# A hybrid attention layer on one core: opening by half tiles, input splits in an idle buffer, and SBUF placement at round addresses

## The edit

It has three parts.

The opening: the first `gdn` unit is moved ahead of the small unit. x is loaded, squared, scaled and turned in halves of a tile (128 tokens by 1024). The gain is loaded as one row, spread over the partitions by four matrix products with `ones`, and applied together with the scale, into the new buffer `xg`. The loads of the first four weight chunks are issued before those of the tables, and the tables are turned behind the third chunk.

The split inputs: from the second pair of rows on, the output and down projections read their split input from `xnT`, whose former content is no longer needed there. Four larger splits serve the output projection, whose loop is now unrolled on TensorE. In the down projection a ring of three pairs is used, with one split for two k-tiles.

The placement: the first buffer starts at a multiple of 2048 bytes and the arena at a multiple of 1024, and the small tables are padded to 64 bytes instead of 32.

```diff
-UNITS = [("small", 0, 0)]
-UNITS += [("gdn", GDN_QKV + 256 * g, g) for g in range(12)]
+UNITS = [("gdn", GDN_QKV, 0), ("small", 0, 0)]
+UNITS += [("gdn", GDN_QKV + 256 * g, g) for g in range(1, 12)]
...
+SMALL = 4
...
+MIXED = ((2, 6), (6, 10), (10, 14), (14, 16))
+RING = 3
+DOWN_ROUNDS = (FKT // 2 - 1) // RING
+assert DOWN_ROUNDS * RING == FKT // 2 - 1
...
-        cursor = [nc.sbuf_base + (-nc.sbuf_base) % 64]
+        cursor = [nc.sbuf_base + (-nc.sbuf_base) % 2048]
 
         def small(name, shape, dt=F32):
             n = 4
             for s in shape[1:]:
                 n *= s
             at = cursor[0]
-            cursor[0] += n + (-n) % 32
+            cursor[0] += n + (-n) % 64
...
+        start_b = small("start_b", [P, NT])
+        arena = cursor[0] + (-cursor[0]) % 1024
...
+        xg = part("xg", 4, [P, NT, D])
+        g_row = part("g_row", 2, [1, D])
...
-        acc = part("acc", 26, [P, 2, SEQ], skip=2080)
-        vT = part("vT", 27, [P, 2, SEQ], skip=32)
+        acc = part("acc", 26, [P, 2, SEQ], skip=2112)
+        vT = part("vT", 27, [P, 2, SEQ], skip=64)
...
-        feat = part("feat", 27, [P, SEQ], skip=32)
+        feat = part("feat", 27, [P, SEQ], skip=64)
...
+        FIRST = ((0, 0), (1, 0), (0, 1), (1, 1))
+
+        def g_bank(b):
+
+            return ps[:, 6 + b if b < 2 else b, :]
+
+        def first_bank(tt, half):
+
+            return {(0, 0): 4, (1, 0): 0, (0, 1): 6, (1, 1): 4}[tt, half]
+
+        def turned_first(tt, half):
+
+            return (xnT[:, 8 * half:8 * half + 8, tt * P:tt * P + P], xnT[:, 8 * half:8 * half + 8, SEQ + tt * P:SEQ + tt * P + P],
+                    ps[:, first_bank(tt, half):first_bank(tt, half) + 2, :].rearrange("p b (k d) -> p (b k) d", d=P))
...
-            for tt in range(NT):
-                sp.dma_start(x_in[:, tt, :], xf[:, tt, :]).then_inc(x_loaded[tt], 16)
+            sp.dma_start(g_row[:, :], norm_mix_g).then_inc(S["g_loaded"], 16)
+
+            def load_x(tt):
+
+                for half in range(2):
+                    cols_ = slice(CHUNK * half, CHUNK * half + CHUNK)
+                    sp.dma_start(x_in[:, tt, cols_], xf[:, tt, cols_]).then_inc(x_loaded[2 * tt + half], 16)
...
+            load_x(0)
+            load_x(1)
+            for c in range(SLOTS):
+                load_first(c)
...
-            def row_chunk(c, it, first, tiles=(0, 1), free=None):
-
-                s, k2, half = c % SLOTS, (c - N2) // 2 % 2, (c - N2) % 2
+            def row_chunk(c, it, x, first, tiles=(0, 1), free=None):
+
+                s, half = c % SLOTS, (c - N2) % 2
                 pe.wait_ge(lo_ready[s], c // SLOTS + 1 + it)
                 for tt in tiles:
                     if tt == tiles[1] and free is not None:
                         pe.wait_ge(*free)
                     for q in range(2):
-                        last = three(ps[:, 4 * tt + 2 * half + q, :], side[:, k2, :], tt, s,
+                        last = three(ps[:, 4 * tt + 2 * half + q, :], x, tt, s,
                                      512 * q, 512 * q + 512, first, False)
...
+            def turn_rows():
+
+                pe.wait_ge(S["rows_loaded"], 16 * 9)
+                for n, m in enumerate((82, 96, P, P, 8)):
+                    last = pe.transpose(ps[:, 4 + n // 4, (n % 4) * P:(n % 4) * P + m], rows[0:m, n, :], ident[0:m, 0:m])
+                last.then_inc(S["rows_turned"], 1)
+
             pe.wait_ge(S["consts"], 2)
-            pe.wait_ge(S["rows_loaded"], 16 * 9)
-            for n, m in enumerate((82, 96, P, P, 8)):
-                last = pe.transpose(ps[:, 4 + n // 4, (n % 4) * P:(n % 4) * P + m], rows[0:m, n, :], ident[0:m, 0:m])
-            last.then_inc(S["rows_turned"], 1)
-            for tt in range(NT):
-                pe.wait_ge(S["xs_ready"], tt + 1)
-                for q in range(4):
-                    if q == 2 and tt == 0:
-                        pe.wait_ge(S["cols_ready"], 1)
-                    for t in range(4):
-                        kt = 4 * q + t
-                        last = pe.transpose(ps[:, 2 * q + t // 2, (t % 2) * SEQ + tt * P:(t % 2) * SEQ + tt * P + P],
-                                            x_in[:, tt, kt * P:kt * P + P], ident[:, :])
-                    if tt == NT - 1:
-                        last.then_inc(S["xt_written"], 1)
+            pe.wait_ge(S["g_loaded"], 16)
+            for b in range(4):
+                mm(g_bank(b), ones[0:1, :], g_row[:, 512 * b:512 * b + 512]).then_inc(S["g_spread"], 1)
+
+            def turn_first(n):
+
+                tt, half = FIRST[n]
+                pe.wait_ge(S["xs_ready"], (1, 3, 3, 4)[n])
+                if n == 3:
+                    pe.wait_ge(xt_first[0], 1)
+                for t in range(8):
+                    kt = 8 * half + t
+                    last = pe.transpose(ps[:, first_bank(tt, half) + t // 4, (t % 4) * P:(t % 4) * P + P],
+                                        xg[:, tt, kt * P:kt * P + P], ident[:, :])
+                last.then_inc(S["xt_written"], 1)
+
+            for n in range(3):
+                turn_first(n)
...
+                    if c in (0, 2):
+                        for tt in range(NT):
+                            pe.wait_ge(xt_first[tt], c // 2 + 1)
...
+                if c == 0:
+                    turn_first(3)
+                if c == 2:
+                    turn_rows()
+                if c == SMALL + 1:
...
-            for j in range(4):
-                if j % 2 == 0:
-                    pe.wait_ge(S["side_ready"], j // 2 + 1)
-                row_chunk(N2 + j, 0, j < 2, (1, 0), (pair_read[1], 2 * (GROUPS // 2) + 1) if j == 0 else None)
-            with pe.Fori(0, KT // 2 - 2) as i:
-                for j in range(4):
-                    if j % 2 == 0:
-                        pe.wait_ge(S["side_ready"], i * 2 + (j // 2 + 3))
-                    row_chunk(N2 + 4 + j, i, False)
-            last_rows(N3 - 4, KT)
+            for j in range(2 * KT - 4):
+                if j in (0, 4, 12, 20):
+                    pe.wait_ge(S["side_ready"], (j + 4) // 8 + 1)
+                if j < 4:
+                    row_chunk(N2 + j, 0, side[:, j // 2, :], j < 2, (1, 0),
+                              (pair_read[1], 2 * (GROUPS // 2) + 1) if j == 0 else None)
+                else:
+                    row_chunk(N2 + j, 0, xnT[:, j // 2, :], False)
+            last_rows(N3 - 4, xnT[:, KT - 2:KT, :], 5)
...
+            def ring_round(i, n):
+                for j in range(n):
+                    if j % 4 == 0:
+                        pe.wait_ge(S["side_ready"], i * RING + (7 + j // 4))
+                    row_chunk(N4 + 4 + j, i * RING, xnT[:, j // 2, :], False)
+
+            with pe.Fori(0, DOWN_ROUNDS - 1) as i:
+                ring_round(i, 4 * RING)
+            ring_round(DOWN_ROUNDS - 1, 4 * RING - 4)
+            last_rows(N5 - 4, xnT[:, 2 * RING - 2:2 * RING, :], 6 + FKT // 2 - 1)
...
-            def turn_x_hi():
-
-                for q in range(4):
-                    act.wait_ge(S["xt_written"], q + 1)
-                    for t in range(4):
-                        kt = 4 * q + t
-                        last = f(xnT[:, kt, 0:SEQ], ps[:, 2 * q + t // 2, (t % 2) * SEQ:(t % 2) * SEQ + SEQ],
-                                 ACT.Identity, scale=cols[:, kt:kt + 1], bias=0.0)
-                    last.then_inc(S["xt_hi"], 1)
-                    if q < 3:
-                        split_hi(act, q + 1)
+            def first_sums(tt, half):
+
+                act.wait_ge(x_loaded[2 * tt + half], 16)
+                chain(f(x_sq[:, 0:CHUNK], x_in[:, tt, CHUNK * half:CHUNK * half + CHUNK], ACT.Square,
+                        accum_out=ss[:, 0, 2 * tt + half:2 * tt + half + 1]))
+                if half == 0:
+                    chain(f(start_b[:, tt:tt + 1], ss[:, 0, 2 * tt:2 * tt + 1], ACT.Identity, scale=1.0 / D, bias=eps_c[:, 0:1]))
+                else:
+                    f(rstd[:, 0, tt:tt + 1], ss[:, 0, 2 * tt + 1:2 * tt + 2], ACT.Sqrt, scale=1.0 / D,
+                      bias=start_b[:, tt:tt + 1]).then_inc(S["sums_ready"], 1)
+
+            def first_hi(n):
+
+                act.wait_ge(S["xt_written"], n + 1)
+                hi, _, src = turned_first(*FIRST[n])
+                f(hi, src, ACT.Copy).then_inc(S["xt_hi"], 1)
...
+            first_hi(0)
             split_hi(act, 0)
-            act.wait_ge(S["cols_ready"], 1)
-            turn_x_hi()
+            first_hi(1)
+            split_hi(act, 1)
+            first_hi(2)
+            split_hi(act, 2)
+            split_hi(act, 3)
+            first_hi(3)
...
+            def mixed_hi(n):
+
+                a, b = MIXED[n]
+                f(xnT[:, a:b, 0:SEQ], yT[:, a:b, :], ACT.Copy).then_inc(S["side_hi"], 1)
...
+            with act.Fori(0, DOWN_ROUNDS) as i:
+                for j in range(4 * RING):
+                    split_hi(act, N4 + SLOTS + j, i * RING)
+                    if j % 4 == 0:
```

(153 more changed lines are left out.)

92 lines of the change are left out of this document (42 added, 50 removed).

## What the kernel has to compute

```python
xn = rmsnorm(x, norm_mix_g)
p = split_cols(xn @ w_in)
# y_fox, y_gdn, y_ml: three mixers over columns of p
y = (gates[:, :, 0] * (y_fox @ w_fox_proj) + gates[:, :, 1] * (y_gdn @ w_gdn_proj)
     + gates[:, :, 2] * (y_ml @ w_ml_proj))
x = x + y.astype(x.dtype) @ w_out
xn = rmsnorm(x, norm_ffn_g)
hid = causal_dwconv(xn @ w_up, ffn_conv_w)
u, gt = hid[..., :D_FF], hid[..., D_FF:]
return rmsnorm(x + (jax.nn.silu(gt) * u) @ w_down, norm_final_g)
```

## Baseline

| what | us |
|---|---|
| median of three runs | 1897.83 (1894.27 to 1905.62) |
| the profiled execution: its own time | 1906.58 |
| its span | 1904.8 |
| TensorE busy | 1860.1 (98%) |
| VectorE busy | 1069.0 (56%) |
| ScalarE busy | 847.6 (44%) |
| GpSimd busy | 453.2 (24%) |
| TensorE waiting for what the profile names, longest entry | 10.1, DMA of `rows`, once |

### One profiled run, no edit

The page is one execution under the profiler, slowest core; times in us unless marked ns, Lnnn a source line. Parts: engine busy times, 40 slices in busy tenths (PEclk is TensorE's granted clock), DMA queues, the critical chain, the costliest instruction groups (busy, mean ns, idle before and its releaser), DMA issues.

```text
span 1904.8 us, 27440 instructions
## 1 busy us (share of the span) xinstructions
PE 1860.1 (98%) x10317; PEld 1593.4 (84%) x10317; DVE 1069.0 (56%) x1315; ACT 847.6 (44%) x1030; POOL 453.2 (24%) x241
## 2 busy tenths in 40 slices
PE   6999999999999999999999999999999999999997
PEld 5888899888877888888888778888888888888886
DVE  4766754355565675555555447666666666533334
ACT  5445443433553354444444454444444444444444
POOL 4212353212122122222222232222222222222223
PEclk9999999999999999999999999999999999999999
DMA  6555543444543456666667545665666656655553
GB/s 179 160 160 169 153 133 111 117 127 144 157 142 111 133 166 192 191 186 182 191 193 244 189 157 172 187 188 178 188 185 185 189 182 189 210 185 181 191 188 128
DMA packets 263139, 324.44 MB, mean 170 GB/s; under 512 B 16746, under 2 KB 230180, under 8 KB 262180
## 3 DMA queue, kind: packets, MB, share of 16 engines
q1 hardware_dynamic: 263076, 323.58, 55.7%
HBM read 321.44 MB, written 2.10 MB: 170 GB/s over the span
## 4 chain that ended last, share of the span: by engine, by line
PE 92%; DVE 3%; ACT 1%; issue 1%; POOL 1%; SPq 1%; DMA 0%; DVEq 0%; ACTq 0%; POOLq 0%
PE ps L518 91%; ACT w_hi L354 1%; DVE w_lo L359 1%; DVE xs L1665 0%; DVE acc L1493 0%; DMA raw<-in_w_in_dram 0%; PE ps L776 0%; SPq L446 0%; PE ps L607 0%; POOL nlv L1782 0%; DVE xnT L1208 0%; SPq L449 0%; PE ps L582 0%; DVE x L1648 0%; DVE dmax L1350 0%
## 5 line engine op out<-in xcount | busy, mean ns | idle before, releaser
L518 PE MATMUL ps<-xnT,w_hi 128*128 128x512 f32 (+1 forms) x2960 | 1055.8, 400 | 11.1 <-DVE xnT L1208 6.3
L354 ACT ACTIVATE w_hi<-raw 128x1024 fp32r<-128x1024 f32 (+1 forms) x601 | 632.8, 1058 | 862.8 <-PE ps L518 845.5
L359 DVE TENSOR_TENSOR w_lo<-raw,w_hi 128x1024 fp32r<-128x1024 f32 (+1 forms) x451 | 565.4, 1260 | 532.6 <-ACT w_hi L354 532.0
L518 PE MATMUL ps<-xnT,w_lo 128*128 128x256 f32 (+1 forms) x2960 | 834.0, 282 | 0.0
L359 POOL TENSOR_TENSOR w_lo<-raw,w_hi 128x1024 fp32r<-128x1024 f32 x150 | 366.5, 2444 | 1368.8 <-ACT w_hi L354 1368.7
L518 PEld LDWEIGHTS ps<-xnT,w_hi 128*128 128x128 f32 (+1 forms) x2960 | 558.4, 189 | 148.0 <-issue 7.7
L518 PEld LDWEIGHTS ps<-xnT,w_lo 128*128 128x128 f32 (+1 forms) x2960 | 561.8, 190 | 0.3
L518 PE MATMUL ps<-w_hi,side 128*128 128x512 f32 x960 | 303.8, 397 | 0.0
L518 PEld LDWEIGHTS ps<-w_hi,side 128*128 128x128 f32 x960 | 180.8, 188 | 45.4 <-DVE side L1605 0.7
L518 PE MATMUL ps<-w_lo,side 128*128 128x512 f32 x480 | 190.3, 396 | 0.0
L518 PE MATMUL ps<-w_hi,xnT 128*128 128x512 f32 x512 | 171.0, 401 | 1.9 <-DVE w_lo L359 1.9
(11 more groups left out here) (320 smaller groups left out, 1269.5 us busy)
## 6 DMA issues: line engine op xcount, KB each, us to landing
raw<-in_w_in_dram SPq DMA_DIRECT2D x256, 512.0 KB, 3.8
raw<-in_w_up_dram SPq DMA_DIRECT2D x176, 512.0 KB, 3.8
raw<-in_w_down_dram SPq DMA_DIRECT2D x88, 512.0 KB, 4.3
raw<-in_w_out_dram SPq DMA_DIRECT2D x32, 512.0 KB, 4.1
raw<-in_w_fox_proj_dram SPq DMA_DIRECT2D x16, 512.0 KB, 3.4
raw<-in_w_gdn_proj_dram SPq DMA_DIRECT2D x16, 512.0 KB, 3.3
raw<-in_w_ml_proj_dram SPq DMA_DIRECT2D x16, 512.0 KB, 3.5
x_in<-in_x_dram SPq DMA_DIRECT2D x2, 1024.0 KB, 5.9
```

The lines of the kernel that those rows point to most:

```text
L354: act.activation(w_hi[:, s, 0:n], raw[:, s, 0:n], ACT.Copy).then_inc(hi_ready[s], 1)
L359: eng.tensor_tensor(w_lo[:, s, 0:n], raw[:, s, 0:n], w_hi[:, s, 0:n], ALU.subtract).then_inc(lo_ready[s], 1)
L518: return pe.matmul(o, l, r, start=start, stop=stop)
```

## Forecast, written ahead of the run

TensorE, 98% busy, was taken to bound the kernel. From 1897.8 us, 8.3 us for the opening and 1 us for fewer idle gaps, about 9 together, gave about 1889 us, 8 times in 10 between 1879 and 1898.

## On the chip

Change in run time: -1.1%.

The changed kernel takes 1880.90 us (median of four runs, 1877.16 to 1884.25) against 1897.23 for the kernel before: 16.3 us less, ratio 0.989 (95% interval 0.986 to 0.992). The forecast was 1889 with 1898 as the upper and 1879 as the lower bound. The median lies inside that range, but the gain is about twice the 9 us that were forecast.

The account below looks back on a forecast made before the run.

Parts of the forecast that it names:

- the opening: Start of the kernel: half tiles let the first chunk start earlier, cutting overhead from 26.5 to 18.2 us, a saving of 8.3 us.
- the new addresses change no operation ... I expect nothing of them: Placement, whole kernel: the regular pace shows no stall that new addresses would cure, so they give nothing.
- should give about nothing: Down projection: larger splits in the idle buffer save work only on engines with room, so the gain is about nothing.
- 11.1 us for the 64 products of a unit: Pace of a four-chunk unit before the change, read as regular and showing no stall that new addresses would cure.
- the work taken off VectorE and ScalarE: Down projection, 1655 to 1890 us: both busy less than half the time, so saving their work gives about nothing.
- 1 us more for fewer idle gaps: Whole kernel: 1 us added to the opening's 8.3 us for somewhat fewer idle gaps; the clock may fall again.
- 18.2 us of the new opening uncovered by products: New opening: overhead left after the change, some 18.2 us, against 26.5 us before.
- near 16: New opening: first chunk starts near 16 us, after loads, squares, scale, turn, rounding and remainder of the first halves.
- two turns of 1.2 us: New opening: the other half's turn and the tables' turn add about 1.2 us each to the overhead.
- 10.7: New opening: loads and squares last until about 10.7 us, before scale, turn, rounding and remainder.
- the first chunks at full clock: Opening: one `gdn` chunk counted as 11.1 / 4 = 2.8 us of products.
- the rest hides behind chunks: New opening: beyond the first chunk's start and the two later turns, remaining work is hidden behind chunks and adds nothing.

## Review

### Why the forecast had the right direction and missed the size

The forecast was 1889 us, all of it from the opening; 1880.9 us were measured, a gain of 16.3 us instead of 9. The forecast had the direction, but mostly by luck: of the 9 us that it expected of the opening came 2 to 4, and 11 us came from a part that it put at nothing. That the median lies in the forecast's range says nothing for its reasons: the opening alone would have left about 1894 to 1896 us, which lies in it as well.

**The main cause.** The output and down projections start a 512-column product every 226.7 ns instead of 234.3 ns. They have 120 chunks of 12 such products, so that is 120 x 12 x 7.6 ns = 10.9 us; the profiles have 3.0 us in the output and 8.2 us in the down projection. The cause is the place of the split input in SBUF relative to the weights that meet it in the product. In these two projections the split input is the stationary operand (loaded into TensorE ahead of each product) and the weights are the moving one. Across the kernels tried, the pace of these products goes with the two offsets, in bytes past a multiple of 2048:

| split input read | its offset | weight slots | pace, ns |
|---|---|---|---|
| `side`, kernel before | 480 | 128 | 234.3 |
| `side`, changed kernel with the arena moved by 32 | 1056 | 0 | 233.4 |
| `side`, arena moved by 32 | 512 | 128 | 232.4 |
| `side` alone at a multiple of 1024 | 1024 | 128 | 232.4 |
| `side`, new placement alone | 1024 | 0 | 226.7 |
| `side` alone moved to the weights' offset | 128 | 128 | 226.7 |
| `xnT`, split inputs alone | 128 | 128 | 226.7 |
| `xnT`, changed kernel | 0 | 0 | 226.7 |
| `side`, changed kernel, its first four chunks of each projection | 1024 | 0 | 227.6 |
| the same with the first buffers moved to 128 | 1024 | 128 | 232.1 |

The row that decides is the sixth: with nothing but `side` moved, to an offset that is not round but equal to that of the weights, the kernel took 1890.25 us, ratio 0.995 (0.992 to 0.998); with `side` moved to a round offset that differs from the weights', it took 1901.40 us, ratio 0.9998. Equal offsets count, roundness doesn't. The last two rows show it from the other side: `side` keeps its offset and the weights move. The fifth row shows that 0 and 1024 pass as equal. The four slots of 512 bytes within one row of the split input all go at the fast pace, so offsets seem to count modulo 512 or less; that is inferred from the code and wasn't tried by itself. The work of other engines isn't the cause: in the down projection of the kernel before the mean distance is 234.3 ns where VectorE, ScalarE and GpSimd are all idle, and 234.3 ns where they work.

Both parts of the change reach this, each alone. The new placement alone gave 226.7 ns and ratio 0.995 (0.992 to 0.998). Reading from `xnT` alone gave 226.7 ns and ratio 0.996 (0.993 to 0.998), since `xnT` lies a multiple of 16 KB behind `w_hi` and `w_lo` in the old placement too. They don't add up.

**The step that failed: "the new addresses change no operation ... I expect nothing of them", and larger splits "should give about nothing".** I read 11.1 us for the 64 products of a unit and a TensorE without waits in the down projection as the sign that nothing could be gained there. But 98% busy is a share of time, not a rate. The pace stood in the trace of the kernel before: its down projection started products every 234.3 ns, while its earlier projections that read `xnT` in the same way had distances of 226 or 227 ns for the same shape in just over half of the cases. That comparison of like with like would have shown 8 ns a product, or 11 us, lying open. The Trainium skill, "TensorE: Matmul & The Clock Gate", section "Back-to-back issue gap", gives N/2.4 + 2.5 ns between isolated products of N columns at the full clock. For 512 columns that makes an estimate of 215.8 ns; the mean pace in these runs never got under 226.7 ns. What I said of the work taken off VectorE and ScalarE was right: it is worth nothing, for in the changed kernel and in the one with `side` moved alone, which still splits the old way, the down projection takes 239.4 and 239.7 us.

**The opening was put at 8.3 us, with 1 us more for fewer idle gaps, and gave 2 to 4.** At the point where the work of both openings is done, the changed kernel stands at 88.3 us and the kernel before at 91.5; the first product of the first norm starts at 91.1 to 91.4 us in the profiles with the new opening and at 92.4 to 95.5 in those with the old, 2.2 us apart on the means. Much later, at the first product with `y_gdn`, the four profiles with the new opening stand at 783.3 to 788.6 us and the seven with the old at 788.5 to 792.1, 3.9 us apart on the means; how much of this is the opening and how much the granted clock, which differs from profile to profile in between, isn't separated. The mechanism was right: the waits of 10.1 us for the tables and 6.3 us for the turned x are gone. But the forecast left 18.2 us of the new opening uncovered by products, and 24 us were measured: 43.45 us less 19.3 us for the small unit and five `gdn` chunks. (Its terms, 15.5 us to the first chunk, called near 16, and two turns of 1.2 us, make 17.9 to 18.4.) Three terms were mis-sized:

- The first full-width product starts at 17.7 us, not near 16. The first chunk needs the first halves of both tiles, and the second tile's sums are ready at 11.7 us, where the forecast had 10.7.
- The forecast counted the first chunks at full clock. In the changed kernel the first 16 products took 4.96 us instead of 2.8 us: starts lie 0.64 us apart for a pair of 768 columns, which is one column per cycle at the lower level of the clock, 1.2 GHz. That is inferred from the pace, for the granted clock reads 1.00 in this stretch (row below). The engine had only transposes and the four products of the gain behind it. The old opening had such a stretch too, 16 products in 5.36 us from 26 us on, and there the granted clock does show it, with 0.70.
- The forecast said that the rest hides behind chunks. It doesn't: VectorE now has the convolution of the first unit in the way, and TensorE waits 1.7 us for a weight chunk and 2.1 us for `feat`.

```profile
17.00:24.00 7.00, 6.32 (x28) 5.61 (x29) 4.03 (x4) 3.52 (x5) 6.17 (x4) 1.00 0.92 139
```

```profile
32.73 1.24 DVE pre L1318
...
36.72 2.91 DVE acc L1583 x2
...
41.27 1.23 DVE w_lo L369
42.49 0.60 DVE feat L1568
43.14 0.31 PE ps L880 x2
```

The second block is the chain of the changed kernel from 32.7 to 43.4 us: the copies and taps of the first `gdn` unit, which the new order puts ahead of the small unit, and only then the chunk and `feat`.

**What of the difference is chance.** The two profiles differ by 24 us, 8 more than the medians. The up projection shows 346.7 or 353.3 ns a pair, 489 or 498 us, and it shows both in the changed kernel from one execution to the next. None of this 9 us can be credited to the change, though it is the largest single term between the two profiles. The forecast knew nothing of it. Executions of the kernel before lie between 1894.3 and 1910.5 us, and this pace is one part of that spread. Which pace the executions behind the two medians had isn't known. Profiles with the same pace can be compared: both kernels profiled again had 353.3 ns a pair and took 1907.63 and 1888.76 us, 18.9 us apart, and the first two profiles without the up projection are 15.1 us apart.

**The sum.** 11.2 us from the output and down projections, 1.7 us from the gates, and 2 to 4 us from the opening make 15 to 17 us, against 16.3 between the medians and 16 to 27 by the interval of the ratio. So the sum fits, at the lower end, and the ratio leaves room for a few us more that no profile shows.

**What stays open.** Why unequal offsets cost 6 to 8 ns a product. What picks the pace of the up projection. What the rule is where the input is the moving operand. In the gates the 1.7 us come from the pairs that read `y_gdn` and `y_ml`, 352.8 ns before and 346.4 after, while the pairs on `xnT` go at 347.0 and 346.6. That looks like the same effect, since `y_gdn` and `y_ml` lie at the offset of `side`, but it isn't shown: these pairs take 347.2 ns in the changed kernel with the arena moved by 32 bytes, where the offsets differ, and 353.3 with the placement alone, where they are equal. Over all pairs the gates take 348.9 ns in the five profiles with arena and weights at their old places, 346.7 in the changed kernel, 346.8 in it with the arena moved, 353.3 with the placement alone, and 352.2 in two others (the old kernel with the arena moved and the changed one with the first buffers moved). The opening was read from traces only and not undone by itself.

### What to carry to other kernels

Compare the distance between starts of products of the same shape from stage to stage; a TensorE that is busy for 100% of a stage can still be 3% slow. Where weights and inputs of a stream of float32r products lie at different offsets in SBUF, try them at the same offset before anything that costs instructions; shown here for 512-column products whose input is the stationary operand. And before crediting a stage's gain to a change, profile the unchanged kernel twice: a stage whose pace moves between two executions of one kernel proves nothing.

### What the runs showed of the hardware that was not expected

- The pace of 512-column float32r products with a 128x128 stationary input depended on where both operands lie: 226.7 ns with equal offsets, 232.1 to 234.3 ns otherwise, with no wait in the profile and the granted clock at 1.00. The intervals of the slow paces repeat in a short cycle (in the kernel before 231, 234, 235, 233, 232, 237, 238 ns and so on), and their mean is the same whether or not VectorE, ScalarE and GpSimd work at that moment. The Trainium skill, same page, section "Step-by-step: what each phase is for", says that loading the next weights takes no bandwidth from the running product, since TensorE reads through two ports. The sentence doesn't lead one to expect that the places of the two operands matter together; here moving one of them by 1696 bytes changed the pace by 3%. How the two reads meet isn't shown.
- The same loop of the same kernel went at 346.7 ns a pair in one execution and at 353.3 in another, over the whole stage of some 490 us, both at the full granted clock.
